# A hybrid decoder layer on eight cores: bf16 weight copies in device memory are dropped, and every weight slab of every tile is cast from f32 as it is loaded

## The chip, the cores and the metric

The kernel runs as one program on all 8 cores of one Trainium2 chip. The cores exchange nothing: core c works on batch element c of the prompt and on 16 of the 128 sample tokens, and all read the same weights. The metric is the device time of the slowest core, in microseconds.

## The reference, cut to what matters

```python
def mixer_block(xn, mem_k, mem_v, ..., w_in, sc_conv_w, w_sc_out, ..., w_ssm_out, w_attn_o, w_merge_o):
    sc_b, sc_c, sc_x, z, xbc, dt_raw, q, gates = jnp.split(xn @ w_in, splits, axis=-1)
    conv_u, sc_new = causal_depthwise_conv(sc_c * sc_x, sc_hist, sc_conv_w)
    y_a = (sc_b * conv_u) @ w_sc_out
    ...                                        # conv and SiLU of xbc, chunked SSD scan, gated group norm
    y_b = group_rmsnorm(y_ssd, ssm_norm_w, SSM_GROUPS) @ w_ssm_out
    ...                                        # attention of q over 256 memory tokens
    y_c = attn @ w_attn_o
    g_a, g_b, g_c = jnp.split(jax.nn.sigmoid(gates), N_BRANCHES, axis=-1)
    return (g_a * y_a + g_b * y_b + g_c * y_c) @ w_merge_o, ...

def swiglu(xn, w_gate, w_up, w_down):
    return (jax.nn.silu(xn @ w_gate) * (xn @ w_up)) @ w_down

# per layer:  x += mixer_block(rmsnorm(x));  x += swiglu(rmsnorm(x));  then a final rmsnorm
```

All arrays are f32. The prompt has 2048 tokens per core and a model width of 1024; the FFN is 2816 wide. The 16 sample tokens of a core go through the same weights, with one recurrent step on their scan states (16 states of 128 x 2048 f32, 1 MiB each) and attention over caches of their own.

## The kernel before

The prompt is worked off in 4 tiles of 512 tokens (tile 0 to 3). Each tile runs through the whole layer, and each needs every weight once more, since the weights do not fit on the chip beside the activations. The host packs the weights into one f32 array `wpk`, cut into slabs: 55 per tile, of 128 partitions by 4096, 3584 or 3072 values. In bf16, as the matmuls read them, these are 1, 0.875 or 0.75 MiB; in f32, as they lie in `wpk`, twice that. Four more slabs serve the memory tokens at the start, so `LOADS`, the list of all loads in their order of use, has 224 entries.

A slab goes to one of three slots, `WR[i % 3]`. Load i can be issued when load i - 3 has been used up (`SLAB_DONE[i - 3]`, a semaphore that the last matmul of that slab raises), and it is issued at the step of the program in which slab i - 2 is first used. So a load has the time of two slabs on TensorE to land.

The order of the work is written out by hand: `ORDER` is one list of steps, and each engine walks through it and does its own part of each step. A wait in one engine's program therefore holds everything that follows on this engine. Per tile the order is:

- the front: `xb` (6 slabs, projections of the scan's inputs), then the scan, with `z` (4), `q` (2), `A` (8) and `OA` (8) woven into it;
- the back: `OB` (8 slabs of 0.75 MiB), `m` (2), `gu` (11, the FFN's gate and up) and `d` (6, the FFN's down projection, four of them of 0.875 MiB).

In the back of tiles 1 and 2 the sample's scan states pass through the chip too: GpSimd issues a load of 1 MiB from `st_ssmT`, multiplies the state by its decay (`s_dec`, 4 instructions), VectorE adds an outer product, and GpSimd issues the store of 1 MiB to `sssmT` (`s_t`). Eight states per tile, the last ones reaching into the next tile's `xb`. Three buffers hold states. `kv` loads (cache_kT and cache_v, f32 to bf16, 0.5 MiB each in bf16) lie in the fronts of tiles 1 and 2.

Weights come in two ways. A **cast load** (`cast_load`) is issued by GpSimd; the DMA reads f32 from `wpk` and writes bf16 to the slot. A **plain load** (`load_slab`) is issued by SyncE and reads bf16 from `wsc`, a copy of the weights in device memory that the kernel makes itself: `store_slab`, also on SyncE, writes a slab from its slot to `wsc`, once, after the cast load has landed. `STORE_AT` says in which tile: slabs of odd number in tile 0, slabs of even number in tile 1 if they are of `xb`, `z`, `q`, `A` or `OA`, and the even ones of `OB`, `m`, `gu` and `d` never; these are cast in all four tiles. A slot that is being stored must not be overwritten, so the next load of that slot also waits for the store (`w_st`).

Of the kernel before, what the change touches and what calls it, by code (L numbers as in the profile page):

```python
# [7 lines left out]
BF16 = mybir.dt.bfloat16  # L8
# [7 lines left out]
NT = SEQ // T  # L16
# [3 lines left out]
NSLOT = 3  # L20
# [44 lines left out]
PLAN, WTOT = slab_plan()  # L65
# [8 lines left out]
LOAD_NO = {k: i for i, k in enumerate(LOADS)}  # L74

NCAST = len(MEM_SLABS) + len(TILE_SLABS)
STORE_AT = {k: 0 if n % 2 else 1 if k[0] in ("xb", "z", "q", "A", "OA") else NT for n, k in enumerate(TILE_SLABS)}


def from_f32(i):  # L80


    return i < NCAST or LOADS[i][0] <= STORE_AT[LOADS[i][1]]

# [340 lines left out]
def build():  # L425
# [225 lines left out]
    def loaded(i):  # L651


        sem = ("w_cl%d" if from_f32(i) else "w_ld%d") % (i % NSLOT)
        return S(sem), 16 * sum(1 for k in range(i % NSLOT, i + 1, NSLOT) if from_f32(k) == from_f32(i))

# [1220 lines left out]
    def pool_program(eng):  # L1877
# [3 lines left out]
        def cast_load(i):  # L1881


            t, name = LOADS[i]
            off, n, _ = PLAN[name]
            if i >= NSLOT:
                pool.wait_ge(*SLAB_DONE[i - NSLOT])
                pool.wait_ge(S("w_st%d" % (i % NSLOT)), 16 * stored(i - 1, i % NSLOT))
            src = bass.AP(tensor=wpk.tensor, offset=off, ap=[[n, 128], [1, n]])
            eng.dma_start(out=WR[i % NSLOT][:, 0:n], in_=src).then_inc(loaded(i)[0], 16)  # L1890
# [109 lines left out]

    def stored(i, slot):

        return sum(1 for k in range(i + 1) if LOADS[k][0] == STORE_AT.get(LOADS[k][1], -1) and k % NSLOT == slot)

    def sp_program(eng):
# [51 lines left out]
        for step in ORDER:  # L2057
            kind = step[0]
            for slab in first_slabs(step):
                i = LOAD_NO[slab]  # L2060
                if slab[0] == STORE_AT.get(slab[1], -1):
                    store_slab(i)
                if i + NSLOT - 1 < len(LOADS) and not from_f32(i + NSLOT - 1):
                    load_slab(i + NSLOT - 1)
            if kind == "gate" and step[2:] == (1, 2):
# [204 lines left out]
```

## Time and profile before

| | us |
|---|---|
| time, median of 3 runs (lowest to highest) | 2047.09 (2045.72 to 2049.63) |
| time of the profiled execution | 2037.04 |
| its span on the slowest core, core 6 | 2035.4 |
| spans of the other cores | 2014.9 to 2032.2 |
| TensorE busy | 1846.8 (91%) |
| VectorE, ScalarE, GpSimd busy | 985.6, 898.7, 429.6 |

All of the rows further down are of core 6. Its DMA work is shared by 16 DMA engines; a share of 1.00 means that all 16 are busy all the time. The page counts the bytes of a DMA on the side that is written: a cast load of a 1 MiB slab counts as 1 MiB, though 2 MiB are read. Tile 0 lies at 75 to 590 us, tile 1 at 590 to 1066, tile 2 at 1066 to 1541 and tile 3 from 1541 on; the backs begin at 368, 855, 1336 and 1813.

### The profile page before, as it was taken

The page shows a single profiled execution, that of the slowest core. Times are in us where ns is not written, and L with a number is a line of the kernel's source. Part 1 is how long each engine was busy: PE and PEld are TensorE (multiplying, and loading weights), DVE is VectorE, ACT ScalarE, POOL GpSimd, SP SyncE. Part 2 cuts the span into 40 slices and gives each one's busy share as a digit, 9 for nine tenths or more (in the row PEclk, how much of TensorE's full clock was granted, in tenths as well). Part 3 has the DMA queues.
Part 4 walks back from the last instruction along what each step waited for, and adds up shares of the span by engine and source line. Part 5 has one row for each costly group of instructions (what it writes and reads, how often), then busy time and mean ns, then how long its engine had stood idle before and what let it go on. Part 6 is the DMA issues. An engine that isn't in the chain of part 4 may idle for free.

```text
span 2035.4 us, 36974 instructions; the slowest of 8 cores (2014.9 to 2035.4 us)
## 1 busy us (share of the span) xinstructions
PE 1846.8 (91%) x12042; PEld 933.3 (46%) x12258; DVE 985.6 (48%) x2208; ACT 898.7 (44%) x2034; POOL 429.6 (21%) x570
## 2 busy tenths in 40 slices
PE   3898999878889999988999999998999999998997
PEld 1454554334344554434444454444444445554642
DVE  3437787132134687524425488724424468733212
ACT  3455764123235666403517576513425567532211
POOL 0002443000000344202320144302321063310000
PEclk9998999989999999999999999999999999999998
DMA  9856777999889787888975455577985333265553
GB/s 202 166 117 117 148 157 146 199 212 195 182 199 215 190 198 167 208 223 215 266 207 175 117 158 145 146 205 197 256 221 206 120 110 111 88 187 136 133 122 98
DMA packets 63178, 348.97 MB, mean 171 GB/s; under 512 B 7136, under 2 KB 8800, under 8 KB 36864
## 3 DMA queue, kind: packets, MB, share of 16 engines
q0 software_dynamic: 27968, 161.30, 43.4%
q1 hardware_dynamic: 35024, 185.29, 26.1%
q8 instruction: 105, 1.72, 0.3%
q14 instruction: 81, 0.66, 0.1%
HBM read 405.18 MB, written 69.56 MB: 233 GB/s over the span
## 4 chain that ended last, share of the span: by engine, by line
PE 72%; DMA 13%; DVE 6%; issue 5%; ACT 4%; DVEq 0%; POOL 0%; SPq 0%; ACTq 0%; POOLq 0%
PE ps L725 34%; DMA WR<-wpk 8%; PE ps L1014 7%; PE ps L953 5%; PE ps L815 4%; PE ps L970 4%; PE ps L797 3%; DMA wsc<-WR 2%; DMA G<-x_sample 2%; PE ps L730 2%; PE ps L980 1%; PE ps L842 1%; PE ps L840 1%; PE ps L893 1%; PE ps L807 1%
## 5 line engine op out<-in xcount | busy, mean ns | idle before, releaser
L725 PE MATMUL ps<-G,WR 128*128 128x512 bf16 (+1 forms) x4104 | 921.6, 373 | 45.1 <-DMA WR<-wpk 31.1
L725 PEld LDWEIGHTS ps<-G,WR 128*128 128x128 bf16 x4224 | 403.8, 99 | 451.3 <-issue 71.5
L1890 POOL DMA_DIRECT2D WR<-wpk x115 | 63.8, 555 | 856.8 <-PE ps L730 267.6
L1494 DVE SCALAR_TENSOR_TENSOR sA<-sA,ps 128x512 f32<-128x512 f32 x96 | 65.9, 687 | 241.1 <-PE ps L970 148.2
L1488 DVE TENSOR_TENSOR HB<-sA,ps 128x512 bf16<-128x512 f32 x88 | 60.2, 688 | 235.3 <-PE ps L725 167.6
L1299 ACT ACTIVATE Ltt<-ps,nbi 128x128 bf16<-128x128 f32 x512 | 146.1, 375 | 61.2 <-PE ps L842 60.7
L1014 PE MATMUL ps<-WR,HB 128*128 128x512 bf16 x688 | 155.3, 383 | 9.9 <-DMA WR<-wpk 6.1
L1408 ACT ACTIVATE sA<-ps 128x512 f32<-128x512 f32 x88 | 52.1, 596 | 172.8 <-PE ps L725 172.6
L953 PE MATMUL ps<-G,WR 128*128 128x512 bf16 x502 | 119.3, 379 | 5.9 <-DVE G L1719 4.6
L815 PE MATMUL ps<-WR,G 128*128 128x512 bf16 x495 | 118.2, 386 | 1.1 <-issue 0.2
L970 PE MATMUL ps<-YN,WR 128*128 128x512 bf16 x502 | 117.3, 384 | 0.7 <-issue 0.2
L1014 PEld LDWEIGHTS ps<-WR,HB 128*128 128x128 bf16 x704 | 68.5, 99 | 94.5 <-issue 16.2
L797 PE MATMUL ps<-xb,dg 128*128 128x512 bf16 x366 | 97.5, 384 | 3.0 <-DVE dg L1491 1.3
L1174 ACT ACTIVATE G<-ps 128x512 bf16<-128x512 f32 (+2 forms) x69 | 47.7, 711 | 114.5 <-PE ps L752 81.7
L1488 DVE TENSOR_TENSOR X<-X,ps 128x512 f32<-128x512 f32 x32 | 22.0, 688 | 149.4 <-PE ps L1014 149.4
L1581 DVE COPY histB<-xb 128x3 bf16<-128x3 bf16 x96 | 19.7, 205 | 137.3 <-ACT xb L1174 135.2
L1923 POOL TENSOR_TENSOR xddt<-HB,dsd 128x512 bf16<-128x512 bf16 x64 | 67.5, 1054 | 82.3 <-DVE Btok L1591 73.7
L1394 ACT ACTIVATE sA<-ps 128x512 f32<-128x512 f32 x64 | 38.2, 597 | 105.3 <-PE ps L725 76.7
L1174 ACT ACTIVATE xb<-ps 128x512 bf16<-128x512 f32 x96 | 57.6, 600 | 60.3 <-PE ps L725 60.1
L1488 DVE TENSOR_TENSOR MCt<-Ltt,MCt 128x512 bf16<-128x512 bf16 x128 | 77.0, 601 | 7.9 <-ACT Ltt L1299 7.8
L1939 POOL TENSOR_TENSOR gst<-gst,eps 128x1 f32<-128x1 f32 x64 | 13.5, 211 | 316.1 <-ACT ynbt L1313 316.1
L970 PEld LDWEIGHTS ps<-YN,WR 128*128 128x128 bf16 x512 | 51.0, 100 | 63.4 <-issue 5.2
(253 smaller groups left out, 2734.0 us busy)
## 6 DMA issues: line engine op xcount, KB each, us to landing
WR<-wpk POOLq DMA_DIRECT2D x73, 1024.0 KB, 11.5
WR<-wsc SPq DMA_DIRECT2D x71, 1024.0 KB, 6.3
wsc<-WR SPq DMA_DIRECT2D x27, 1024.0 KB, 10.1
WR<-wpk POOLq DMA_DIRECT2D x32, 768.0 KB, 9.7
WR<-wsc SPq DMA_DIRECT2D x32, 768.0 KB, 5.2
G<-st_ssmT POOLq DMA_DIRECT2D x12, 1024.0 KB, 12.1
sssmT<-G POOLq DMA_DIRECT2D x12, 1024.0 KB, 9.2
wsc<-WR SPq DMA_DIRECT2D x12, 768.0 KB, 7.8
```

The costliest lines, as they stand in the source:

```text
L725: ins = pe.eng.matmul(bank[:, t0:t0 + cn], w3[:, k, c0:c0 + 128], G1[:, k, t0:t0 + cn], start=k == 0, stop=k == 7)
L797: ins = pe.eng.matmul(bank[:, :], dg[n % 2][:, k, :], xb[n % 2][:, k:k + T], start=k == 0, stop=k == 3)
L815: ins = pe.eng.matmul(bank[:, :], G1[:, k, j * 128:(j + 1) * 128], w3[:, k, :], start=k == 0, stop=k == 7)
L953: ins = pe.eng.matmul(bank[:, :], w3[:, k, :], src[:, k, :], start=k == 0, stop=k == 7)
L970: ins = pe.eng.matmul(bank[:, :], w3[:, k, :], YN[:, k, :], start=k == 0, stop=k == 15)
L1014: ins = pe.eng.matmul(banks[j][:, :], hT_v[:, k0 + k, j * 128:(j + 1) * 128], w3[:, k, :], start=k0 + k == 0, stop=k0 + k == 21)
L1174: return act.eng.activation(out=out, in_=in_, func=AF.Copy, scale=scale)
L1299: ins = act.eng.activation(out=Lt[n % 3][:, hh, :], in_=BANK[step][:, hh * 128:(hh + 1) * 128], func=AF.Exp, bias=nbi[:, h0 + hh:h0 + hh + 1])
L1488: return dve.eng.tensor_tensor(out=out, in0=in0, in1=in1, op=op)
L1494: return dve.eng.scalar_tensor_tensor(out=out, in0=in0, scalar=scalar, in1=in1, op0=op0, op1=op1)
L1890: eng.dma_start(out=WR[i % NSLOT][:, 0:n], in_=src).then_inc(loaded(i)[0], 16)
L1923: eng.tensor_tensor(out=xdd[n % 2].rearrange(h8, h=8), in0=xs_v[:, j, g * 512:(g + 1) * 512].rearrange(h8, h=8), in1=fap(dsd4[:, j, g * 8: ...
```

## The change

`wsc`, the stores to it and the loads from it are gone. All 224 loads are cast loads on GpSimd's queue, each at the step at which it was issued before. The wait for `w_st` is gone with the stores; the wait for `SLAB_DONE[i - 3]` stays.

```diff
-NCAST = len(MEM_SLABS) + len(TILE_SLABS)
-STORE_AT = {k: 0 if n % 2 else 1 if k[0] in ("xb", "z", "q", "A", "OA") else NT for n, k in enumerate(TILE_SLABS)}
-def from_f32(i):
-    return i < NCAST or LOADS[i][0] <= STORE_AT[LOADS[i][1]]
...
     def loaded(i):
-        sem = ("w_cl%d" if from_f32(i) else "w_ld%d") % (i % NSLOT)
-        return S(sem), 16 * sum(1 for k in range(i % NSLOT, i + 1, NSLOT) if from_f32(k) == from_f32(i))
+        return S("w_cl%d" % (i % NSLOT)), 16 * (i // NSLOT + 1)
...
         def cast_load(i):
             if i >= NSLOT:
                 pool.wait_ge(*SLAB_DONE[i - NSLOT])
-                pool.wait_ge(S("w_st%d" % (i % NSLOT)), 16 * stored(i - 1, i % NSLOT))
...
                 i = LOAD_NO[slab] + NSLOT - 1
-                if i < len(LOADS) and from_f32(i):
+                if i < len(LOADS):
                     cast_load(i)
...
-        def store_slab(i):
-            sp.wait_ge(*loaded(i))
-            eng.dma_start(out=scratch(name), in_=WR[i % NSLOT][:, 0:PLAN[name][1]]).then_inc(S("w_st%d" % (i % NSLOT)), 16)
-        def load_slab(i):
-            sp.wait_ge(S("w_st%d" % (first % NSLOT)), 16 * stored(first, first % NSLOT))
-            sp.wait_ge(*SLAB_DONE[i - NSLOT])
-            sp.wait_ge(S("w_st%d" % (i % NSLOT)), 16 * stored(i - NSLOT, i % NSLOT))
-            eng.dma_start(out=WR[i % NSLOT][:, 0:PLAN[name][1]], in_=scratch(name)).then_inc(loaded(i)[0], 16)
```

Three places in the order of instructions matter. The first is GpSimd at the start of the FFN of tile 1. `PTt<-st_ssmT` is the load of the third state, `G<-G,sB` the decay of a state, `sssmT<-G` its store; `mg_mm` and `fu_mm` are raised by the matmuls of the `m` and `gu` slabs. Before:

```order
L1901 DMA PTt<-st_ssmT 128x2048 [waits mT]
L1890 DMA WR<-wpk 128x4096 [waits pB_mm]
L1994 TENSOR_TENSOR G<-G,sB 128x512 [waits nxm,hs_ld,st_ld0]
L1994 TENSOR_TENSOR G<-G,sB 128x512 x3
L1890 DMA WR<-wpk 128x4096 [waits mg_mm]
L1994 TENSOR_TENSOR G<-G,sB 128x512 [waits st_ld1]
L1994 TENSOR_TENSOR G<-G,sB 128x512 x3
L1980 DMA sssmT<-G 128x2048 [waits s_st]
L1890 DMA WR<-wpk 128x4096 [waits fu_mm]
```

and now:

```order
L1890 DMA PTt<-st_ssmT 128x2048 [waits mT]
L1879 DMA WR<-wpk 128x4096 [waits pB_mm]
L1879 DMA WR<-wpk 128x4096 [waits mg_mm]
L1983 TENSOR_TENSOR G<-G,sB 128x512 [waits nxm,hs_ld,st_ld0]
L1983 TENSOR_TENSOR G<-G,sB 128x512 x3
L1879 DMA WR<-wpk 128x4096 [waits mg_mm]
L1879 DMA WR<-wpk 128x4096 [waits fu_mm]
L1983 TENSOR_TENSOR G<-G,sB 128x512 [waits st_ld1]
L1983 TENSOR_TENSOR G<-G,sB 128x512 x3
L1969 DMA sssmT<-G 128x2048 [waits s_st]
L1879 DMA WR<-wpk 128x4096 [waits fu_mm]
```

There are twice as many weight loads between the same state instructions, each with its wait for a slab to be used up. The second place is the same queue at the end of the FFN of tile 1, from the decay of the seventh state on (`dq_mm` and `dn_mm` are raised by the `d` slabs). Before:

```order
L1994 TENSOR_TENSOR G<-G,sB 128x512 [waits st_ld0]
L1994 TENSOR_TENSOR G<-G,sB 128x512 x3
L1890 DMA WR<-wpk 128x4096 [waits dq_mm]
L1890 DMA WR<-wpk 128x3584 [waits dn_mm]
L1901 DMA G<-st_ssmT 128x2048 [waits s_tb,so1]
L1980 DMA sssmT<-PTt 128x2048 [waits s_st]
L1994 TENSOR_TENSOR G<-G,sB 128x512 [waits st_ld1]
```

and now:

```order
L1983 TENSOR_TENSOR G<-G,sB 128x512 x3
L1879 DMA WR<-wpk 128x3584 [waits fu_mm]
L1879 DMA WR<-wpk 128x4096 [waits dq_mm]
L1879 DMA WR<-wpk 128x3584 [waits dq_mm]
L1879 DMA WR<-wpk 128x3584 [waits dn_mm]
L1879 DMA WR<-wpk 128x4096 [waits dq_mm] x2
L1879 DMA WR<-wpk 128x4096 [waits dn_mm]
L1890 DMA G<-st_ssmT 128x2048 [waits s_tb,so1]
L1969 DMA sssmT<-PTt 128x2048 [waits s_st]
L1983 TENSOR_TENSOR G<-G,sB 128x512 [waits st_ld1]
```

The load of the eighth state now stands behind the first three weight loads of the next tile. The third place is SyncE in the same FFN, before:

```order
L2043 DMA WR<-wsc 128x4096 [waits mg_mm]
L2043 DMA WR<-wsc 128x4096 [waits fu_mm]
L2009 DMA MCt<-nrm_bc 128x1024 [waits nxm]
L2043 DMA WR<-wsc 128x4096 [waits fu_mm] x4
L2043 DMA WR<-wsc 128x3584 [waits fu_mm]
L2043 DMA WR<-wsc 128x3584 [waits dq_mm]
```

and now, from the load of the next tile's input on:

```order
L1994 DMA YN<-x_prompt 128x1024 [waits mT]
L1994 DMA YN<-x_prompt 128x1024 x3
L1994 DMA MCt<-nrm_bc 128x1024 [waits nxm] x2
L2058 DMA y_prompt<-ostg 128x1024 [waits fin] x2
L2105 DMA ssv<-sB 128x256 [waits s_yv]
```

SyncE has no weight loads left. The programs of TensorE, VectorE and ScalarE hold the same work in the same order; only the semaphores that TensorE waits on for a slab differ.

## Rows read from the trace of the kernel before

**Rows 1.** The page: the span, and the DMA queues (packets, MB, share of 16 engines).

```profile
span 2035.4 us, 36974 instructions; the slowest of 8 cores (2014.9 to 2035.4 us)
...
q0 software_dynamic: 27968, 161.30, 43.4%
q1 hardware_dynamic: 35024, 185.29, 26.1%
```

**Rows 2.** Windows: backs of tiles 0, 1, 2. Columns end in granted clock, DMA share, GB/s.

```profile
368.00:450.00 82.00, 61.80 (x265) 26.07 (x268) 20.40 (x29) 11.90 (x22) 5.80 (x11) 0.92 0.97 209
450.00:542.00 92.00, 79.57 (x409) 40.32 (x416) 22.44 (x30) 33.38 (x53) 5.28 (x10) 0.98 0.93 189
542.00:590.00 48.00, 42.23 (x205) 19.56 (x209) 6.47 (x10) 1.94 (x2) 2.64 (x5) 0.93 0.96 203
...
855.00:930.00 75.00, 65.68 (x326) 29.86 (x331) 24.40 (x37) 15.14 (x33) 4.30 (x8) 0.98 0.88 238
930.00:1025.00 95.00, 89.86 (x505) 43.32 (x511) 40.32 (x57) 42.36 (x57) 36.47 (x43) 0.96 0.89 231
1025.00:1066.00 41.00, 40.28 (x233) 19.74 (x238) 7.16 (x11) 2.05 (x2) 6.22 (x8) 1.00 0.75 209
...
1336.00:1408.00 72.00, 62.33 (x289) 27.73 (x292) 22.25 (x31) 13.65 (x27) 4.31 (x8) 0.98 0.88 244
1408.00:1499.00 91.00, 87.17 (x512) 43.20 (x520) 38.32 (x58) 42.37 (x57) 36.35 (x42) 1.00 0.91 234
1499.00:1541.00 42.00, 41.14 (x239) 20.22 (x245) 7.74 (x13) 1.94 (x2) 7.31 (x10) 1.00 0.79 213
```

**Rows 3.** Windows, same columns: the fronts, and tile 3's back.

```profile
75.00:368.00 293.00, 270.19 (x2093) 145.07 (x2128) 185.15 (x450) 167.09 (x411) 78.08 (x107) 0.97 0.71 144
...
590.00:855.00 265.00, 251.50 (x1725) 129.65 (x1756) 176.57 (x428) 163.98 (x411) 79.59 (x110) 0.99 0.82 192
...
1066.00:1336.00 270.00, 258.40 (x1780) 132.09 (x1812) 180.69 (x456) 168.44 (x400) 75.74 (x99) 0.99 0.52 146
...
1541.00:1813.00 272.00, 262.19 (x1801) 134.13 (x1831) 172.28 (x454) 172.75 (x437) 76.61 (x86) 0.99 0.37 122
1813.00:1880.00 67.00, 63.55 (x474) 31.50 (x480) 21.77 (x39) 12.35 (x29) 2.64 (x5) 1.00 0.65 159
1880.00:2020.00 140.00, 134.88 (x970) 70.31 (x986) 26.18 (x38) 23.34 (x40) 3.69 (x7) 0.98 0.48 116
1918.00:1964.00 46.00, 45.57 (x379) 23.45 (x383) 8.25 (x12) 7.16 (x12) 1.58 (x3) 1.00 0.56 138
```

**Rows 4.** Waits of TensorE, 368 to 590 us: total, times, longest (us).

```profile
PE ps L725 <- DMA WR<-wpk: 21.1, 12, 4.4
```

**Rows 5.** Waits of TensorE, 855 to 1066 us.

```profile
PE ps L725 <- DMA WR<-wpk: 5.2, 2, 3.7
```

**Rows 6.** Waits of GpSimd, whole span.

```profile
POOL WR L1890 <- DMA wsc<-WR: 96.5, 8, 16.8
```

**Rows 7.** The page's DMA issues: count, KB written each, median us to landing.

```profile
WR<-wpk POOLq DMA_DIRECT2D x73, 1024.0 KB, 11.5
WR<-wsc SPq DMA_DIRECT2D x71, 1024.0 KB, 6.3
wsc<-WR SPq DMA_DIRECT2D x27, 1024.0 KB, 10.1
...
WR<-wsc SPq DMA_DIRECT2D x32, 768.0 KB, 5.2
```

**Rows 8.** The weight slots' tile view: GpSimd's issues, duration ns min/median/max.

```profile
L1890 POOL DMA_DIRECT2D WR<-wpk x115: 527/528/662, 1.5 to 1997.1; - x115
```

**Rows 9.** Timeline of GpSimd, 1040 to 1060 us: start, us, then the idle time before.

```profile
1045.21 0.53 POOL L1890 DMA_DIRECT2D WR<-wpk  x1 [11.48 <-PE ps L1014]
1047.82 0.53 POOL L1901 DMA_DIRECT2D G<-st_ssmT  x1 [2.08 <-issue]
...
1056.86 4.04 POOL L1994 TENSOR_TENSOR G<-G,sB 128x512 f32<-128x512 f32 x4 [7.96 <-DMA G<-st_ssmT]
```

More of the change, by code:

```diff
@@ L436, in build @@
     wpk = din("wpk", [WTOT])
-    wsc = nc.dram_tensor("wsc", [WTOT], BF16, kind="Internal").ap()
     nrm_bc = din("nrm_bc", [128, 4, D])
@@ L1999, in pool_program @@
                 eng.tensor_tensor(out=gsv, in0=gsv, in1=fap(mhalf[:, 0:1], [[0, 64]]), op=ALU.pow).then_inc(S("s_grs"), 1)
-    def stored(i, slot):
-        return sum(1 for k in range(i + 1) if LOADS[k][0] == STORE_AT.get(LOADS[k][1], -1) and k % NSLOT == slot)
     def sp_program(eng):
@@ L2026, in next_nrm @@
             load_nrm(k)
-        def scratch(name):
-            off, n, _ = PLAN[name]
-            return bass.AP(tensor=wsc.tensor, offset=off, ap=[[n, 128], [1, n]])
-        def store_slab(i):
-            name = LOADS[i][1]
-            sp.wait_ge(*loaded(i))
-            eng.dma_start(out=scratch(name), in_=WR[i % NSLOT][:, 0:PLAN[name][1]]).then_inc(S("w_st%d" % (i % NSLOT)), 16)
-        def load_slab(i):
-            name = LOADS[i][1]
-            first = LOAD_NO[(STORE_AT[name], name)]
-            sp.wait_ge(S("w_st%d" % (first % NSLOT)), 16 * stored(first, first % NSLOT))
-            sp.wait_ge(*SLAB_DONE[i - NSLOT])
-            sp.wait_ge(S("w_st%d" % (i % NSLOT)), 16 * stored(i - NSLOT, i % NSLOT))
-            eng.dma_start(out=WR[i % NSLOT][:, 0:PLAN[name][1]], in_=scratch(name)).then_inc(loaded(i)[0], 16)
         load(cons[:], cons_in, "cld")
@@ L2058, in sp_program @@
             kind = step[0]
[L2059 to L2064, printed above, removed]
             if kind == "gate" and step[2:] == (1, 2):
```

## The prediction, made before the changed kernel had run

> **What bounds the kernel now.** I read the page first, then a table of windows by stage, then who waits for what in the stages that looked odd. TensorE is busy 91% of the span, so what counts is its idle time and what ends it. The windows [rows 2, 3] show where it idles: in tile 0's back it works 61.8 + 79.6 + 42.2 = 183.6 us out of 222, while in the backs of tiles 1 and 2 it works 195.8 of 211 and 190.6 of 205. What ends the idle time in tile 0 is the landing of a weight slab, 12 times for 21.1 us on the FFN's and gates' line alone [rows 4]; the same wait is 5.2 us in all of tile 1's back [rows 5]. The last columns of the windows say why: the 16 DMA engines are busy 0.97, 0.93 and 0.96 of tile 0's back. There the DMA engines set the pace. Tiles 1 and 2 stand just short of that, at 0.75 to 0.91, with TensorE in front; the fronts of tiles 2 and 3 have room, at 0.52 and 0.37. So the change must be costed in time of the 16 DMA engines, stage by stage, and not in bytes of device memory.
>
> **Prices.** The plain queue (SyncE's) takes 26.1% of 2035.4 us for 185.29 MB [rows 1]: 2.87 us of all 16 engines per MB, or 3.0 us per MiB, for a load from the copy and for a store to it. GpSimd's queue takes 43.4%, 883 us, for 161.30 MB. In it are 32 transfers of scan states, 33.6 MB that are not cast; at 2.87 they take 96 us. The other 787 us are for 127.7 MB of casts: 6.16 us per MB, 6.5 us per MiB that is written. A plain load turned into a cast load therefore costs **+3.45 us of all DMA engines per MiB**, and a dropped store gives back 3.0. Lower bound: in a quiet stretch, 1918 to 1964, three cast and three plain loads of 1 MiB take 0.56 of 46 us, 25.8 us [rows 3]. If a cast, which reads twice the bytes, costs just twice a plain load there, that is 5.7 and 2.9, a swap of +2.9. Upper bound: the difference of the median times to landing, 11.5 - 6.3 = 5.2 [rows 7]. I take 3.45, as it is made from the same mix of load and contention that the stages have.
>
> Over the kernel, 71 + 32 x 0.75 + 6 x 0.875 = 100.25 MiB are swapped [rows 7] (the six of 896 KB by the slab plan), and 37.75 MiB of stores go. Net: 346 - 113 = +233 us of DMA time on top of 69.5% of the span, 1415 us; that makes 81%. On the average there is room; by stage there is not.
>
> **Tile 0's back, 368 to 590.** All loads are cast already, so only the stores go: 4 of `OB`, 1 of `m`, 5 of `gu`, 3 of `d`, together 11.75 MiB, 35 us. DMA need falls from 79.5 + 85.6 + 46.1 = 211 to 176 us, below TensorE's 183.6. The waits of loads for a store, 96.5 us in GpSimd's queue [rows 6], go with them. With the DMA engines still at 0.9 some slabs come late; I take 192 us for the stretch: **-30** (bounds: -46 if TensorE also gets its full clock back, since 61.8, 79.6 and 42.2 us at 0.92, 0.98 and 0.93 are 174 us at 1.00, plus 2 of other waits; -20 if slabs keep coming late).
>
> **Backs of tiles 1 and 2.** Here half of the slabs are swapped, and nothing is given back. Need before is share times window; then +3.45 per swapped MiB; then I divide by 0.95, the share that tile 0's back ran at (211 of 222) and so about the most that two slabs of lead allow.
>
> - 855 to 930: 66.0 + 4.25 MiB (14.7) = 80.7, / 0.95 = 85.0, against 75: +10.0.
> - 930 to 1025: 84.6 + 5 MiB (17.3) = 101.9, / 0.95 = 107.3, against 95: +12.3.
> - 1025 to 1066: 30.8 + 3.75 MiB (12.9; two of them are the next tile's first `xb` slabs) = 43.7, / 0.95 = 46.0, against 41: +5.0.
> - 1336 to 1408: 63.4 + 14.7 = 78.1, / 0.95 = 82.2, against 72: +10.2.
> - 1408 to 1499: 82.8 + 17.3 = 100.1, / 0.95 = 105.4, against 91: +14.4.
> - 1499 to 1541: 33.2 + 12.9 = 46.1, / 0.95 = 48.5, against 42: +6.5.
>
> Together **+58**. The states are what makes these stages so full: they are the two FFNs through which the samples' scan states pass in and out.
>
> **Tile 3.** Its back carries no states: 0.65 x 67 = 43.6 + 14.7 = 58.3 of 67, and 0.48 x 140 = 67 + 24 = 91 of 140 [rows 3]. TensorE stays in front; **+2** for slabs that come late in the first part.
>
> **The fronts.** Tile 1: 13 MiB swapped (+45) and 13 MiB of stores dropped (-39), 217 to 223 of 265 us, no change. Tile 2: 140 + 26 x 3.45 = 230 of 270, 0.85. Tile 3: 101 + 90 = 191 of 272, 0.70. That is where tile 0's front (0.71) and tile 1's (0.82) stand now, and TensorE's idle time in tile 1's front is 13.5 us against 11.6 and 9.8 in those of tiles 2 and 3 [rows 3]. So this cover costs at most 2 and 4 us; **+3**. Were the cover gone (a share at 0.95), each front would pay for every further swapped MiB in full.
>
> **GpSimd's queue.** It issues 109 more DMAs at 0.53 us [rows 8], 58 us on an engine that is 79% idle. Each comes with a wait for its slot, behind which prep, decay and state work is queued; but the slot is free when TensorE reaches that same step, and the users of that work are later steps. One place is different. The load of the eighth state is issued at 1047.8 now [rows 9]. It moves behind the next tile's third slab load, which waits for the end of the `d` matmuls, about 1066; landing then takes 1056.9 - 1047.8 = 9 us, more if the engines are full, and the decay 4: about 1079 to 1082, where the state is wanted shortly after 1080. VectorE, and behind it TensorE's banks, may wait; **+2** for both tiles (0 to 8).
>
> A rule speaks against moving loads to this engine. First the row: 115 issues took 527 ns at least, 528 in the median, 662 at most [rows 8]; the longest exceeds the median by 0.13 us, so 109 more of them risk at most 15 us in all, on an engine with idle time. The Trainium skill (SBUF — State Buffer, section "SBUF: two separate sides") says that a DMA issued from GpSimd has its descriptors written by GpSimd, which VectorE locks out of their shared port during a 2-port operation, so that the transfer stands still; by it the loads of the scan stages, where VectorE is busiest, would come late; if it held here, the 15 us would come on top of the sum, 2097, or more. I give this 3 in 100, and count it in the rival of the one queue.
>
> **The sum.** -30 + 58 + 2 + 3 + 2 = +35. The profiled execution took 2037.0, so its like would take 2072. The median of the runs is 10 us above it (2047.1), so the forecast is **2082**, 1.7% slower.
>
> **The rivals.**
> - *The same mechanism at the low price, no change*: +2.9 per MiB and engines that can run at 0.97, as they do in 368 to 450. Tile 1's back is then +5.7, +7.2 and +2.0, tile 2's +6.0, +9.3 and +3.5, 34 in all, against -33 in tile 0 (189 us for the stretch): about 2048. For it: the quiet stretch. Against it: the busy ones are where it must hold. 8 in 100.
> - *Faster*: tile 0's back drops to TensorE's own time at full clock, -46, and the swaps cost the low price, +34: 2035. The deciding point is a gain in tile 0 that exceeds the loss in the other two backs; with the loss at the low price that is so from 34 us on. If the states' transfers can lag without being missed, the loss vanishes and it is 2047 - 30 = 2017. For it: 38 us of idle time are there to be had, and VectorE needs a state only a slab or two later. Against it: states lie in GpSimd's same queue, between the slabs. 14 in 100.
> - *One queue for all*: GpSimd's waits (for the norm at the start of the FFN, for VectorE before a state store, for a state's landing) now stand ahead of every weight load, where half of them went by SyncE. The DMA engines then idle while a load could run, and reach only 0.88, as in 855 to 930. Tile 1's back becomes +16.7, +20.8, +8.7, tile 2's +16.8, +22.8, +10.4: 96 in place of 58, with tile 0's gain at 25 and the fronts at +10: 2047 + 96 - 25 + 14 = 2132. (The 14 are 10 for the fronts, 2 for tile 3 and 2 for the eighth state.) For it: in the order, the load of `gu` slab 2 stands behind the first state's decay, which waits for the norm. Against it: that wait stood ahead of the same cast load before. 22 in 100.
> - *The forecast's own case*, 56 in 100, 2062 to 2105.
>
> **How the numbers follow.** Eight in ten: from 2038, which leaves out most of the faster case, up to 2130, which takes in most of the one-queue case. A measurement of this kernel can tell about 0.2% (4 us) from no change. Faster 0.14; same 0.06, as the no-change case is a narrow band with the rest of it on the slower side; slower 0.80.
>
> **What would show it.** Tile 0's back shorter by 25 to 35 us, with the DMA share at or below 0.93 and few waits for slabs. The backs of tiles 1 and 2 longer by 25 to 32 us each, DMA share at 0.95 and TensorE waiting on cast loads in the `gu` stage. GpSimd's DMA queue near 75% of the span and SyncE's near 6%. No new waits for slabs in the fronts and in tile 3. The forecast is wrong if the two backs lengthen by under 15 us each (the price or the states' slack), or by over 40 with a share under 0.9 (the queue).

## The result, and the profile after

The changed kernel took 2085.97 us (median of 4 runs, 2084.49 to 2088.07); the kernel before took 2048.36 us beside it (2045.72 to 2054.02). The ratio is 1.0181, with a 95% interval of 1.0157 to 1.0205: slower by 38 us. The forecast was 2082, a ratio of 1.0171. The profiled execution of the changed kernel took 2084.49 us, with a span of 2083.0 us on core 4; its rows below are of that core.

The page, to be read against [rows 1] and [rows 7]:

```profile
span 2083.0 us, 37056 instructions; the slowest of 8 cores (2061.6 to 2083.0 us)
PE 1872.1 (90%) x12258; PEld 936.4 (45%) x12258; DVE 1021.1 (49%) x2208; ACT 901.9 (43%) x2034; POOL 489.5 (24%) x679
...
q0 software_dynamic: 43664, 266.42, 70.4%
q1 hardware_dynamic: 13424, 40.58, 6.1%
...
WR<-wpk POOLq DMA_DIRECT2D x144, 1024.0 KB, 10.2
```

GpSimd's queue carries 105.12 MB more and took 70.4% of 2083.0 us in place of 43.4% of 2035.4: 1466 against 883 us. That makes 5.55 us of all 16 DMA engines per MB of added cast load, 5.8 per MiB. SyncE's queue gave up 144.71 MB and 404 us: 2.8 per MB, 2.9 per MiB. One number of this page was not foreseen: VectorE does the same 2208 instructions and is busy for 1021.1 us, where it was 985.6.

The windows, cut near the same steps as [rows 2] and [rows 3]; columns: window, length, busy (x instructions) of PE, PEld, DVE, ACT, POOL, then granted clock, DMA share, GB/s. First the backs of tiles 0, 1 and 2, then the fronts of tiles 2 and 3:

```profile
366.50:428.00 61.50, 53.55 (x240) 23.64 (x241) 16.11 (x24) 8.10 (x14) 4.75 (x9) 0.94 0.92 171
428.00:522.00 94.00, 86.99 (x463) 44.51 (x461) 27.21 (x35) 37.20 (x61) 6.86 (x13) 0.98 0.82 146
522.00:559.50 37.50, 37.50 (x199) 17.97 (x198) 6.10 (x9) 1.94 (x2) 2.63 (x5) 1.00 0.82 140
...
825.00:909.00 84.00, 66.69 (x305) 29.00 (x304) 20.60 (x32) 12.48 (x27) 6.34 (x12) 0.92 0.93 204
909.00:1020.50 111.50, 97.16 (x541) 46.36 (x540) 41.98 (x62) 44.94 (x62) 38.70 (x48) 0.95 0.94 196
1020.50:1063.00 42.50, 40.50 (x240) 19.66 (x239) 6.80 (x10) 2.05 (x2) 5.32 (x9) 1.00 0.90 159
...
1336.00:1415.00 79.00, 60.68 (x271) 26.34 (x270) 17.67 (x25) 10.89 (x22) 6.34 (x12) 0.94 0.94 214
1415.00:1528.00 113.00, 99.63 (x556) 47.63 (x555) 44.52 (x63) 45.25 (x63) 39.04 (x48) 0.95 0.93 196
1528.00:1572.00 44.00, 41.24 (x236) 19.68 (x235) 7.58 (x15) 2.06 (x3) 4.70 (x8) 0.96 0.87 160
...
1063.00:1336.00 273.00, 258.24 (x1806) 130.83 (x1805) 192.69 (x455) 169.50 (x400) 96.38 (x132) 1.00 0.84 153
1572.00:1859.00 287.00, 269.59 (x1830) 135.46 (x1829) 192.63 (x452) 173.91 (x437) 95.70 (x119) 0.98 0.64 128
```

Tile 0's back takes 193 us, where it took 222. The backs of tiles 1 and 2 take 238 and 236, where they took 211 and 205, at DMA shares of 0.87 to 0.94. These are the stages the forecast spoke of, by nearly the sizes it gave. The last row, tile 3's front, is another matter. It takes 287 us in place of 272, and its DMA share of 0.64 leaves plenty of room.

Who waits for slabs on TensorE, in three stretches: 366 to 560, 825 to 1063 and 1333 to 1575 us (total, times, longest):

```profile
PE ps L970 <- DMA WR<-wpk: 6.7, 2, 4.6
PE ps L715 <- DMA WR<-wpk: 5.8, 2, 4.1
```

```profile
PE ps L715 <- DMA WR<-wpk: 19.0, 6, 4.8
PE ps L970 <- DMA WR<-wpk: 7.8, 2, 4.8
```

```profile
PE ps L715 <- DMA WR<-wpk: 19.0, 7, 6.6
PE ps L970 <- DMA WR<-wpk: 6.9, 2, 4.7
```

The wait for slabs has moved. L715 is the line that was L725 before: its wait fell from 21.1 to 5.8 us in tile 0 [rows 4] and rose from 5.2 to 19.0 us in tile 1 [rows 5]. GpSimd's waits for a store [rows 6] are gone. In tile 3's front TensorE waits for no slab at all, and in its back once, for 1.4 us. So what lengthened that front is something else.

### The profile page after: what moved, and what is told of

It is laid out like the page before. It is cut to its first block, busy times and chain, and to the rows that moved or that the text cites. A ratio compares the mean times of both kernels' runs of the same rounds, so it can differ in the third digit from the quotient of the medians.

```text
span 2083.0 us, 37056 instructions; the slowest of 8 cores (2061.6 to 2083.0 us)
## 1 busy us (share of the span) xinstructions
PE 1872.1 (90%) x12258; PEld 936.4 (45%) x12258; DVE 1021.1 (49%) x2208; ACT 901.9 (43%) x2034; POOL 489.5 (24%) x679
## 3 DMA queue, kind: packets, MB, share of 16 engines
q0 software_dynamic: 43664, 266.42, 70.4%
## 4 chain that ended last, share of the span: by engine, by line
PE 70%; DMA 12%; DVE 7%; issue 5%; ACT 4%; POOL 1%; DVEq 0%; SPq 0%; ACTq 0%; POOLq 0%
PE ps L715 34%; DMA WR<-wpk 10%; PE ps L1004 7%; PE ps L943 5%; PE ps L960 4%; PE ps L787 3%; PE ps L805 3%; DMA G<-x_sample 2%; PE ps L970 2%; PE ps L720 2%; PE ps L832 1%; PE ps L830 1%; DVE smx L1481 1%; DVE yb L1478 1%; PE ps L797 1%
## 5 line engine op out<-in xcount | busy, mean ns | idle before, releaser
L715 PE MATMUL ps<-G,WR 128*128 128x512 bf16 (+1 forms) x4224 | 943.2, 374 | 47.9 <-DMA WR<-wpk 43.8
L715 PEld LDWEIGHTS ps<-G,WR 128*128 128x128 bf16 x4224 | 406.0, 99 | 464.1 <-issue 81.4
L1879 POOL DMA_DIRECT2D WR<-wpk x224 | 125.2, 559 | 1042.8 <-PE ps L715 327.9
L1004 PE MATMUL ps<-WR,HB 128*128 128x512 bf16 x704 | 155.9, 382 | 8.8 <-DMA WR<-wpk 4.8
L970 PE MATMUL ps<-WR,HB 128*128 128x512 bf16 x256 | 65.0, 411 | 24.0 <-DMA WR<-wpk 22.8
L1478 DVE TENSOR_TENSOR MCt<-Ltt,MCt 128x512 bf16<-128x512 bf16 x128 | 81.9, 640 | 7.3 <-ACT Ltt L1289 7.1
## 6 DMA issues: line engine op xcount, KB each, us to landing
WR<-wpk POOLq DMA_DIRECT2D x144, 1024.0 KB, 10.2
```

Of the source, the lines that this page charges most:

```text
L715: ins = pe.eng.matmul(bank[:, t0:t0 + cn], w3[:, k, c0:c0 + 128], G1[:, k, t0:t0 + cn], start=k == 0, stop=k == 7)
L970: ins = pe.eng.matmul(bank[:, :], mT_v[:, k, j * 128:(j + 1) * 128], w3[:, k, :], start=k == 0, stop=k == 7)
L1004: ins = pe.eng.matmul(banks[j][:, :], hT_v[:, k0 + k, j * 128:(j + 1) * 128], w3[:, k, :], start=k0 + k == 0, stop=k0 + k == 21)
L1478: return dve.eng.tensor_tensor(out=out, in0=in0, in1=in1, op=op)
```

## The experiments

All are made from the kernel before. Two things are made choosable in it: the tile in which a slab is stored to `wsc` (`STORE_AT`, NT for never), and how load i is made. Where the form is "plain_gpsimd", `cast_load` issues the DMA on GpSimd's queue with `wsc` as its source. Stages are measured between issues of loads, a front from `xb` 0 to `OB` 0 and a back from there to the next tile's `xb` 0, as the median of the 8 cores in the profiled execution. They are gathered here, so that each experiment can be read from its line:

| kernel | ratio to before (95%) | tile 0's back | tile 1's back | tile 2's back | tile 3's front |
|---|---|---|---|---|---|
| before | 1 | 219.8 | 203.4 | 202.0 | 269.2 |
| after | 1.0181 (1.0157 to 1.0205) | 189.3 | 231.2 | 230.4 | 283.9 |
| E1 | 1.0193 (1.0163 to 1.0223) | 188.6 | 230.4 | 229.6 | 283.1 |
| E2 | 1.0375 (1.0325 to 1.0425) | 216.9 | 231.0 | 229.9 | 286.0 |
| E3 | 1.0096 (1.0076 to 1.0116) | 216.2 | 203.2 | 203.0 | 286.1 |
| E4 | 1.0100 (1.0078 to 1.0123) | 213.3 | 201.9 | 204.4 | 286.7 |
| E5 | 1.0631 (1.0582 to 1.0680) | 218.0 | 260.2 | 263.8 | 285.8 |
| E6 | 1.0251 (1.0215 to 1.0287) | 195.7 | 240.9 | 228.8 | 285.7 |
| E7 | 1.0152 (1.0109 to 1.0195) | 197.3 | 237.8 | 230.3 | 268.5 |
| E8 | 1.0118 (1.0056 to 1.0180) | 224.2 | 205.1 | 205.4 | 284.3 |
| E9 | 1.0522 (1.0493 to 1.0551) | 214.3 | 250.5 | 250.6 | 285.8 |

### E1: a long GpSimd instruction put behind the load it held up

GpSimd's timeline after, in tile 3's front (start, duration, then the idle time before):

```profile
1658.06 0.23 POOL L1986 TENSOR_SCALAR YN<-YN 128x64 f32<-128x64 f32 x1 [12.03 <-DVE YN L1839]
1658.44 10.61 POOL L1988 TENSOR_TENSOR YN<-YN,mhalf 128x64 f32<-128x64 f32 x1
1669.02 0.61 POOL L1879 DMA_DIRECT2D WR<-wpk  x1
```

The load of slab `A` 0 stands behind a power operation of 10.6 us. Before, SyncE issued it, and the power was behind nothing. On all cores it now comes 12.5 us later after the first `z` load (45.8 us, before 33.3), close to the 15 us that the front lost. The obvious story is that the two work loads collide in one queue.

```diff
-            elif kind == "s_yn" and step[1] == 2:
+            elif step == ("q", NT - 1, 0):
                 pool.wait_ge(S("s_dve"), V_DVE["gv"])
```

> The changed kernel with one step moved on GpSimd alone: in tile 3 the 10.6 us power operation of the sample's group norm (128x64) stands behind the cast load of slab A 0, no longer ahead of it. Theory of the shared queue: that load was issued 12.5 us late in all eight cores, TensorE then waited for it and for the scan about 5 us and the scan lost its lead; the time falls by 5 to 12 us, to 2074 to 2081. Rival, the loss of 15 us in tile 3's front comes from VectorE alone, whose operations on two inputs in SBUF are longer there: no change, 2084 to 2088.

Measured: 1.0193, no gain over the changed kernel's 1.0181. The load does come 12.5 us earlier (33.3 us after the `z` load again), and the stretch from there to the first `OB` load is 186.1 us in place of 173.4: 219.4 against 219.2 in sum. The story falls. The late load is only where the loss shows first.

### E2 to E4: which part of the backs costs what

E2 keeps every load a cast, and puts back the 13 stores of tile 0's back (nobody reads them). E3 also loads those 13 odd slabs of tiles 1 to 3 plain, by SyncE, and so leaves the backs as they were before. E4 does the same loads from GpSimd's queue.

```diff
+STORE_AT = {k: 0 if k in ODD and k[0] not in FRONT else NT for k in TILE_SLABS}
+def how(i):
+    t, k = LOADS[i]
+    return "cast"                                                              # E2
+    return "plain_sync" if t != "mem" and t > STORE_AT[k] else "cast"          # E3
+    return "plain_gpsimd" if t != "mem" and t > STORE_AT[k] else "cast"        # E4
```

> The changed kernel plus the 13 stores of the odd slabs of OB, m, gu and d in tile 0, which nobody reads (all loads stay cast loads). It measures what the dropped stores gave back. Theory: tile 0's back goes from 191 us to 222 us again and nothing else moves, 2086 + 30 = 2116 (2110 to 2122). Rival, the gain in tile 0 came from SyncE or the fronts: under 2100.

> As the one before, and the odd slabs of OB, m, gu and d are read in tiles 1 to 3 from the copy by SyncE, as in the kernel before; the fronts are all cast. Both theories of the backs (time of the DMA engines, one queue): the backs of tiles 1 and 2 fall back to 157 to 165 us each, so the time is that of before plus the loss of the fronts, 2048 + 17 = 2065 (2060 to 2070). If the fronts' loss only followed from the backs it would be 2048 to 2053.

> As the one before, but these plain loads are issued by GpSimd, at the place of the cast loads; the order on GpSimd is that of the changed kernel. Theory of DMA time: the price of a cast is what counts, so the backs are as short as with SyncE, 2065 to 2070. Theory of the one queue: half or more of the loss of the backs (47 us or more in all) stays, 2090 to 2112.

Measured: the stores cost 1.0375 - 1.0181 = 0.019, some 40 us (30 to 50 by the interval; E2's ratio rests on two executions, 11 us apart). In the stages 28 of them lie in tile 0's back, and 3.4 in tile 1's front (272.2 after 268.8). The casts in the backs cost 1.0375 - 1.0096 = 0.028, 57 us. In the stages these are 231.0 - 203.2 and 229.9 - 203.0. What remains in E3, 0.0096 or 20 us (16 to 24), is the fronts: its stages show +17 in tile 3's, +3 in tile 2's and +5 in tile 1's, and -6 in tile 0.

E4 equals E3 within their intervals. Windows of tile 1's back, its `OB`, `gu` and `d` parts, E3 first (SyncE), then E4 (GpSimd):

```profile
852.00:918.00 66.00, 59.35 (x286) 26.36 (x284) 18.38 (x29) 10.94 (x23) 4.30 (x8) 0.97 0.84 229
918.00:1021.50 103.50, 96.83 (x561) 47.19 (x560) 44.38 (x66) 46.57 (x66) 35.20 (x41) 0.98 0.93 235
1021.50:1063.00 41.50, 41.05 (x243) 20.08 (x244) 7.55 (x12) 2.05 (x2) 4.82 (x9) 1.00 0.70 153
```

```profile
848.00:914.00 66.00, 60.39 (x297) 27.08 (x295) 19.67 (x31) 11.55 (x24) 6.67 (x13) 0.97 0.87 238
914.00:1017.00 103.00, 96.44 (x549) 46.86 (x547) 43.13 (x63) 45.87 (x66) 38.52 (x48) 0.97 0.91 229
1017.00:1058.00 41.00, 40.93 (x242) 20.02 (x243) 7.05 (x12) 2.05 (x2) 5.38 (x9) 1.00 0.75 158
```

GpSimd's weight loads now stand behind its waits for norm, states and VectorE, and the stretch is 210 us in place of 211. The rival of one queue for all is refuted: in the backs it matters what a load costs the DMA engines, not who issues it.

### E5 and E9: DMA time without a cast

E5 is E3 with a useless transfer ahead of each plain load in the backs of tiles 1 and 2, from device memory to device memory, of the slab's bytes. E9 has it behind the load.

```diff
         def load_slab(i):
...
+            if LOADS[i][0] < NT - 1:                        # E5: here. E9: behind the load
+                eng.dma_start(out=<wx, n/2 f32 per row>, in_=<wpk, n/2 f32 per row>).then_inc(S("w_dm"), 16)
             eng.dma_start(out=WR[i % NSLOT][:, 0:n], in_=scratch(name)).then_inc(loaded(i)[0], 16)
```

> The kernel of e3 (backs read from the copy by SyncE, fronts all cast) with one useless transfer ahead of each of the plain loads in the backs of tiles 1 and 2: as many bytes as the slab has in bf16, from device memory to device memory, on SyncE's queue. Nobody waits for it before the end, and GpSimd's queue is as short as in e3. Theory of DMA time: a swap cost 3.45 us of all DMA engines per MiB, this costs about 3.0, so the backs lengthen again by 45 to 55 us in all and the ratio to the kernel before goes from 1.010 to 1.032 to 1.037. If the landing of casts, not the engines' time, were what hurt, the ratio would stay near 1.010.

> The kernel with the useless transfers of e5, but each is issued behind its plain load instead of ahead of it, so that no slab has to wait for the one issued with it. Theory of DMA time: the engines have the same work as in e5, so most of the loss stays, ratio 1.040 to 1.060. If the loss of e5 was the slab's place behind the filler in the same queue, it falls to 1.010 to 1.025.

Measured: 1.0631 and 1.0522. E9 lies in its expected range, E5 far above its own. The queue of E9, and of E3 without the filler:

```profile
q1 hardware_dynamic: 24656, 114.51, 17.3%
```

```profile
q1 hardware_dynamic: 20912, 89.86, 13.1%
```

The shares are of 2150.5 and 2052.3 us: 372 and 269 us. The filler took 103 us for 24.65 MB, 4.4 per MiB, and the two backs of E9 lengthened by 47.3 + 47.6 = 95 us. DMA time alone, with no cast and no work for GpSimd, brings the loss. It comes nearly one for one once the engines are full, as E9's `gu` part of tile 1 shows:

```profile
935.00:1063.00 128.00, 101.87 (x552) 48.06 (x550) 42.70 (x62) 46.14 (x69) 33.44 (x39) 0.90 1.00 236
```

What failed in E5's expectation is the price of the filler, which I had taken for that of a plain load, and its place. Ahead of the load it costs 0.011 more than behind, each ratio taken against the kernel before beside it. The time of the DMA engines is the time that packets took while all 8 cores ran; whether the engines themselves or the device memory that the cores use at once makes packets last, no run here separates.

### E6 to E8: what lengthens tile 3's front

E6 has all backs cast, and the fronts of tiles 2 and 3 loaded plain, by GpSimd. E7 has the same by SyncE. For this E6 and E7 store the fronts' slabs, the odd ones in tile 0 and the even ones in tile 1. E8 goes the other way. It is the kernel before, plus a small DMA on GpSimd (32 KiB from device memory to device memory) with the same wait, at each place in those two fronts where the changed kernel has a weight load.

```diff
+STORE_AT = {k: NT if k[0] not in FRONT else 0 if k in ODD else 1 for k in TILE_SLABS}       # E6, E7
+    return "plain_gpsimd" if t in (2, 3) and k[0] in FRONT else "cast"                      # E6 (E7: "plain_sync")
...
                 if i < len(LOADS) and from_f32(i):                                          # E8
                     cast_load(i)
+                elif i < len(LOADS) and LOADS[i][0] >= 2 and LOADS[i][1][0] in ("xb", "z", "q", "A", "OA"):
+                    pool.wait_ge(*SLAB_DONE[i - NSLOT])
+                    eng.dma_start(out=<wx, 128 x 64 f32>, in_=<wpk, 128 x 64 f32>).then_inc(S("w_dm"), 16)
```

> The changed kernel, but in the fronts of tiles 2 and 3 the slabs are read in bf16 from a copy (odd ones stored in tile 0, even ones in tile 1, as in the kernel before), issued by GpSimd at the places of the cast loads. Theory of the issue: what lengthens tile 3's front by 15 us is that GpSimd issues DMAs there, which holds up VectorE's operations on two inputs in SBUF and GpSimd's own; the loss stays, ratio 1.017 to 1.021. Theory of DMA load in the front: it goes, ratio 1.008 to 1.012.

> As the one before, but issued by SyncE. Both theories: the fronts of tiles 2 and 3 are those of the kernel before, 272 and 269 us; ratio 1.008 to 1.012. VectorE's busy time falls back from 1021 to about 986 us.

> The kernel before, with 56 small DMAs more: at each place in the fronts of tiles 2 and 3 where the changed kernel issues a cast load, GpSimd waits for the slot and issues a transfer of 128 rows of 256 bytes, device memory to device memory. Their DMA time is next to nothing. Theory of the issue: tile 3's front goes from 269 to 280 us or more, ratio 1.005 to 1.009. Theory of DMA load: no change, ratio 0.998 to 1.002.

Measured, windows of tile 3's front of E6, E7 and E8, each of its slowest core:

```profile
1588.00:1875.00 287.00, 267.43 (x1826) 134.37 (x1825) 194.00 (x449) 173.95 (x437) 95.00 (x118) 0.98 0.39 128
```

```profile
1583.00:1855.00 272.00, 261.18 (x1803) 133.88 (x1833) 172.71 (x454) 172.52 (x437) 77.14 (x87) 1.00 0.39 127
```

```profile
1578.00:1865.00 287.00, 268.23 (x1830) 134.79 (x1829) 193.51 (x453) 173.50 (x437) 93.48 (x117) 0.98 0.38 125
```

The DMA share is the same 0.38 or 0.39 in all three. Plain loads by GpSimd leave the loss in full (E6); the same loads by SyncE take it away (E7); small DMAs by GpSimd beside SyncE's loads bring all of it (E8, +15 us, 283 to 285 on every core; tile 2's front also grew, from 272.2 to 276.6). E8's ratio, 1.0118 (1.0056 to 1.0180), is above the 1.005 to 1.009 that I expected; its profiled execution is the slowest of its four, and other stages in it are longer by 2 to 4 us too. With all loads cast it is no longer, at a share of 0.64. So neither the cast nor the DMA engines lengthen this front. What does is that GpSimd issues the loads, each with its wait for a slot. VectorE's busy time goes with it: 194.0 and 193.5 us where GpSimd issues, 172.7 where it does not.

VectorE by form in this front: kernel before, changed kernel, E8 (form, count, then busy us, mean ns, idle before):

```profile
L1488 DVE TENSOR_TENSOR MCt<-Ltt,MCt 128x512 bf16<-128x512 bf16 x32 | 17.5, 548 | 1.1 <-ACT Ltt L1299 1.1
L1488 DVE TENSOR_TENSOR yb<-yb,sB 128x512 f32<-128x512 f32 x16 | 12.6, 788 | 2.8 <-DVE yb L1488 2.8
L1488 DVE TENSOR_TENSOR yb<-ps,eac 128x512 f32<-128x512 f32 x16 | 10.9, 683 | 1.2 <-PE ps L868 1.2
L1491 DVE TENSOR_SCALAR smx<-smx 128x2 f32<-128x2 f32 x8 | 2.6, 320 | 0.9
```

```profile
L1478 DVE TENSOR_TENSOR MCt<-Ltt,MCt 128x512 bf16<-128x512 bf16 x32 | 20.8, 650 | 0.9 <-ACT Ltt L1289 0.9
L1478 DVE TENSOR_TENSOR yb<-yb,sB 128x512 f32<-128x512 f32 x16 | 17.4, 1085 | 2.8 <-DVE yb L1478 2.6 <-POOL sB L1941 0.2
L1478 DVE TENSOR_TENSOR yb<-ps,eac 128x512 f32<-128x512 f32 x16 | 10.9, 682 | 0.0
L1481 DVE TENSOR_SCALAR smx<-smx 128x2 f32<-128x2 f32 x8 | 7.4, 930 | 0.8
```

```profile
L1489 DVE TENSOR_TENSOR yb<-yb,sB 128x512 f32<-128x512 f32 x16 | 18.4, 1149 | 2.8 <-DVE yb L1489 2.8
L1492 DVE TENSOR_SCALAR smx<-smx 128x2 f32<-128x2 f32 x8 | 7.3, 917 | 0.8
```

Only some forms grow. `yb<-ps,eac`, with one input in PSUM (`ps`), stays at 683. `yb<-yb,sB` and `MCt<-Ltt,MCt`, with both inputs in SBUF, and the small `smx<-smx`, from SBUF to SBUF, grow. One case of the last, in the changed kernel, with GpSimd beside it (start and duration):

```profile
1693.50 3.55 DVE L1481 TENSOR_SCALAR smx<-smx 128x2 f32<-128x2 f32 x1
1693.33 0.61 POOL L1879 DMA_DIRECT2D WR<-wpk  x1 [1.72 <-PE ps L715]
1693.97 1.05 POOL L1912 TENSOR_TENSOR xddt<-HB,dsd 128x512 bf16<-128x512 bf16 x1
1694.97 1.05 POOL L1922 TENSOR_TENSOR Sf<-Sf,eac 128x512 f32<-128x512 f32 x1
1695.97 1.04 POOL L1941 TENSOR_TENSOR sB<-HB,cons 128x512 f32<-128x512 bf16 x1
```

The operation takes 0.17 us in the median of its eight in this front. Here it begins while GpSimd issues a load, and lasts 3.55 us, until three further GpSimd instructions have ended. In the kernel before its longest was 1.07 us, about one GpSimd instruction, and there GpSimd issued 2 weight loads in this front; now it issues 29.

The issue alone does not do it. Here is `MCt<-Ltt,MCt` beside an issue in the changed kernel, then beside computing instructions of GpSimd in the kernel before:

```profile
1686.00 0.41 DVE L1478 TENSOR_TENSOR MCt<-Ltt,MCt 128x512 bf16<-128x512 bf16 x1
1685.99 0.62 POOL L1879 DMA_DIRECT2D WR<-wpk  x1 [0.47 <-issue]
...
1668.54 0.95 DVE L1488 TENSOR_TENSOR MCt<-Ltt,MCt 128x512 bf16<-128x512 bf16 x1
1668.15 1.06 POOL L1923 TENSOR_TENSOR xddt<-HB,dsd 128x512 bf16<-128x512 bf16 x1
1669.15 1.24 POOL L1933 TENSOR_TENSOR Sf<-Sf,eac 128x512 f32<-128x512 f32 x1
```

It needs 0.42 us when GpSimd does nothing. Beside the issue it takes no longer; beside computing it is held until one GpSimd instruction ends, though the next follows without a gap. The timelines of all 8 cores say the same. The table counts, per core in tile 3's front, the VectorE operations of forms that can grow (those that exceed their undisturbed length by over 0.15 us at least once there), by what GpSimd does beside them: how many, by how much they grow in all, and the most for one.

| GpSimd beside the operation | before | after | E8 |
|---|---|---|---|
| a DMA issue alone | 4, 0.0 us, 0.04 | 14, 0.1 us, 0.08 | 16, 0.1 us, 0.08 |
| computing, no issue ahead of it | 34, 10.0 us, 0.90 | 17, 3.8 us, 0.87 | 16, 3.7 us, 0.88 |
| computing that follows an issue without a gap | none | 15, 27.2 us, 3.92 | 14, 26.7 us, 3.91 |

The sum grows by 21 us, which is what VectorE's busy time grows by. So the price is that of computing queued directly behind an issue: an operation that meets it can be held over several GpSimd instructions, and every hold of more than 1 us in this front is such a one. The Trainium skill (SBUF — State Buffer, section "Who interferes with whom") says that VectorE and GpSimd share one pair of ports, which whoever issues first holds for the whole instruction, and that VectorE wants it with two inputs in SBUF or in a 2-port mode. The forms that grow, the one that does not, and the holds of up to one instruction agree with that; that VectorE is kept out over several GpSimd instructions in a row is what these rows add. Why it is so behind an issue and not elsewhere stays open, and so does whether an issue without the wait ahead of it would do the same, as E8 adds both.

Why tile 3's front loses 15 us by it and tile 2's 3 to 4, though VectorE's busy time grows by 20 and 12 us, was not tried. Cores 1 to 5 and 7, whose traces hold all matmuls of this front (those of core 6 lack some 30), split the 15 us, in their median: TensorE is idle for 18 us in place of 8, and busy for 266 us in place of 261, at a granted clock of 0.98 in place of 0.99.

The totals of E6 and E7 (1.0251, 1.0152) are above what I expected (1.017 to 1.021 and 1.008 to 1.012). Against the changed kernel their backs are longer, tile 0's by 6 to 8 us and tile 1's by 7 to 10; the stores of `OA` slabs, which reach into the backs, may be why, which was not tried. E6 against E7 is still clean: 0.0099, 20 us.

### B1 to B3: is there a faster version?

The changed kernel is faster than the one before in one place, tile 0's back, where the stores are gone. B1 to B3 seek that gain without the price. They are the kernel before, but some back slabs get to `wsc` by a cast from `wpk` that GpSimd issues in tile 0's front, not by a store. B1: 8 slabs (7 MiB) in 16 halves; B2: 5 slabs (4 MiB) in 10 halves; B3: the same 5, whole.

```diff
+COPIED = [("OB", 1), ("OB", 3), ("OB", 5), ("OB", 7), ("m", 1)]     # B2, B3; B1 also ("gu", 1), ("gu", 3), ("gu", 5)
...
+                if slab[0] == 0 and TILE_SLABS.index(slab[1]) in COPY_AT:      # GpSimd, spread over tile 0's front
+                    eng.dma_start(out=<wsc, part of the slab>, in_=<wpk, the same part>).then_inc(S("w_cp"), 16)
...
-                if slab[0] == STORE_AT.get(slab[1], -1):
+                if slab[0] == STORE_AT.get(slab[1], -1) and slab[1] not in COPIED:
                     store_slab(i)
```

> The kernel before, but eight slabs (OB 1, 3, 5, 7, m 1, gu 1, 3, 5; 7 MiB) are not stored from their slot in tile 0's back: GpSimd casts them from wpk to the copy in 16 half transfers in tile 0's front, where the DMA engines have room. If a cast from device memory to device memory costs as much as one to a slot (6.5 us per MiB), the front's share goes from 0.71 to 0.87 and holds its time, and tile 0's back loses 7 of 11.75 MiB of stores: 18 to 22 us less, ratio 0.989 to 0.992. If it costs half as much again or VectorE is slowed by the 16 issues, the front takes back 10 us or more: 0.995 to 1.003.

> As the one before with five slabs (OB 1, 3, 5, 7 and m 1; 4 MiB) in 10 half transfers. Tile 0's back loses 4 MiB of stores where its DMA share was 0.97: 10 to 13 us less, ratio 0.994 to 0.996; the front has more room than above, so where that one loses in the front this one should lose less.

> As b2, the same five slabs (4 MiB), but each copied by one transfer in place of two halves: 5 issues of GpSimd in tile 0's front in place of 10. In b2 the front lost 4 us and the back gained 5 by the profile. If the loss in the front comes from the number of GpSimd's issues, it halves and the ratio is 0.992 to 0.996; if it comes from slab loads that stand behind a copy in the same queue, whole copies hold them up longer and the ratio is 0.996 to 1.001.

| | ratio to before (95%) | tile 0's front, from `xb` 1 | tile 0's back |
|---|---|---|---|
| before | 1 | 295.7 | 219.8 |
| B1 | 1.0001 (0.9965 to 1.0037) | 308.7 | 208.8 |
| B2 | 0.9953 (0.9910 to 0.9996) | 299.7 | 215.1 |
| B3 | 0.9973 (0.9959 to 0.9987) | 302.2 | 211.2 |

B2 and B3 lie 0.5 and 0.3% below the kernel before; both intervals end below 1, if barely. B3 was to show whether the front's loss goes with the number of GpSimd's issues: with 5 in place of 10 it did not shrink (+6.5 against +4.0), and the ratio fell where I had put it for slab loads that stand behind a whole copy. By the stages alone gain and loss in tile 0 nearly cancel (+4.0 and -4.7 in B2, where I had expected 10 to 13 us less in the back; +6.5 and -8.6 in B3), so where the rest comes from stays open. The stages show why there is no more to be had. A cast from device memory to device memory is dear: B2's queue 0 took 45.4% of 2026.9 us where it took 43.4% of 2035.4, so 37 us for 4.19 MB, 8.8 per MB, and the front that takes it is no empty place.

## Why the forecast came out near, by its own steps

The forecast's terms and what the profiled executions show for each, as windows of [rows 2] and [rows 3] against those above:

| term | forecast | measured |
|---|---|---|
| tile 0's back without stores | -30 | -29 (222 to 193) |
| backs of tiles 1 and 2 | +58 | +58 (211 to 238, 205 to 236) |
| tile 3's back | +2 | +2 |
| fronts | +3 | +18 (tile 1 about 0, tile 2 +3, tile 3 +15) |
| eighth state | +2 | 0.6, counted in tile 2's front (from its first `xb` to its first `z` load 64.2, now 64.8) |
| up to 366 us | 0 | -1.5 |
| sum | +35 | +47 |

**The failed step is the fronts.** It read: "this cover costs at most 2 and 4 us; **+3**", and of GpSimd's 109 further DMAs that they lie on an engine that is 79% idle and that the users of the work behind them are later steps. Both sentences look at the DMA share and at GpSimd's own time. Neither asks what one instruction of VectorE takes beside a GpSimd that issues loads between its own work. E8 shows that this alone is worth 15 us in tile 3's front. The forecast did weigh the shared port, but in one direction only: VectorE locks GpSimd out, and a transfer stands still. On that it was right to give it little: the longest issue is 662 ns, as before, and a 1 MiB slab lands 10.2 us after its issue in the median, before 11.5 [rows 7].

```profile
L1879 POOL DMA_DIRECT2D WR<-wpk x224: 527/530/662, 1.5 to 2044.7; - x112
```

It was the other engine, VectorE, that was held. The sentence "No new waits for slabs in the fronts and in tile 3" came true but for one of 1.4 us in tile 3's back, and the front was longer all the same: I had looked for the loss in a wait for slabs only. The trace of before held a sign, in VectorE's durations by form. The same `yb<-yb,sB` in tile 0's front, where GpSimd issued 27 weight loads:

```profile
L1488 DVE TENSOR_TENSOR yb<-yb,sB 128x512 f32<-128x512 f32 x16 | 16.6, 1039 | 2.8 <-DVE yb L1488 2.8
```

1039 ns, against the 788 of tile 3's front with 2. The forecast also compared idle times of TensorE on core 6, whose trace holds 12042 of 12258 matmuls, so these are somewhat too long.

**Why 2082 was near 2086 all the same.** The measured terms give 2037 + 47 = 2084, and to that I would have had to add the 10 us by which the profiled execution lay under the median; the changed kernel's profiled execution lay 1.5 us under its own. The 12 us that the sum lacked and the 8.5 us of this offset that did not come back nearly cancel: that the total came so near is luck. By ratios alone the parts are: stores -0.019, casts in the backs +0.028, fronts +0.010, or -40, +57 and +20 us (their sum is the measured ratio by the way they are made, and no check). By these the dropped stores gave back more than the 30, but E2's interval, 10 us to either side, reaches it; the fronts' 16 to 24 us hold the 18.

**The price of a swap** was 2.9 per MiB (5.8 less 2.9), the low bound of the forecast's range and not its 3.45. The stages agree: shares times windows make 181.4 us of DMA time in tile 1's back before and 221.2 now, for 13 MiB swapped, 3.1 per MiB. (Priced as the forecast did it, all casts of the changed kernel at once, a cast took 1466 - 96 us for 232.9 MB, 6.2 per MiB in place of 6.5.) But the backs of tiles 1 and 2 ran at shares of 0.87 to 0.94, not at 0.95. With 2.9, tile 1's back would be 78.3 / 0.93 + 99.1 / 0.94 + 41.7 / 0.90 = 236 us, against 238 measured. So two misses of opposite sign made +58, the price too high and the share that the engines reach too high; the mechanism, that these backs are bound by DMA time, is shown by E3, E4 and E9.

**Tile 0's back** fell by what was forecast, with shares of 0.92 and 0.82 and TensorE busy for 178 of its 193 us. **The queues** took 70.4% and 6.1%, forecast near 75% and 6%. **The rivals**: one queue for all is refuted by E4. "Faster" and "no change" needed states that lag unmissed, or engines at 0.97; at the low price, which did hold, the backs still lost 58 us.

## What to carry to other kernels

Cost a DMA by the time of the DMA engines in the stage where it lies, and read that from the share of that stage: where it stood at 0.70 to 0.93, 103 us more of DMA time were paid with 95 us (E9), and tile 3's front was no longer at 0.64 than at 0.39. But a DMA issued by GpSimd also has a price that no DMA share shows: where GpSimd's own computing follows the issue without a gap, VectorE's operations beside it were held for up to 3.9 us. So compare VectorE's mean durations by form between a stretch with many such issues and one with few before calling them hidden. A late instruction beside a loss of the same size is not yet its cause; E1 moved it, and the loss stayed.

## What the runs showed of the hardware that was not expected

- VectorE operations were held by up to 0.9 us beside GpSimd's computing, by nothing beside a DMA issue alone, and by up to 3.9 us beside computing that follows an issue without a gap.
- A transfer from device memory to device memory took 4.4 us of all 16 engines per MiB in E9, where a load to the chip took 2.9. With a cast on the way it took 8.8 per MB, 9.2 per MiB, in B2.
- In the changed kernel one core of each neighbouring pair takes 15 to 19 us longer than the other: 2076.3 and 2061.6, 2079.0 and 2062.9, 2083.0 and 2064.0, 2081.9 and 2065.3 us. In the kernel before, the pairs differed by 6 to 18 us. Most of the gap arises in the `gu` parts of tiles 1 and 2, 5 to 9 us in each. The Trainium skill (HBM Reference, section "Specifications (TRN2)") says that the two cores of a pair share one memory domain and its bandwidth; whether that is the cause was not tried.
- A GpSimd power operation on 128 x 64 values takes 10.6 us, as long as 20 DMA issues.
